# A hybrid decoder step: forget gates by column halves, attention scores in the output banks, one more group turned by DMA

**Trace summary.** How to read it: one execution, slowest core, us unless ns; L and a number is a source line. 1 busy time by engine, 2 the same in 40 slices (tenths; PEclk the granted TensorE clock), 3 DMA queues, 4 the chain that set the end, 5 groups by cost and what they waited for, 6 DMA issues and landing times.

```text
span 905.5 us, 14440 instructions; the slowest of 8 cores (900.1 to 905.5 us)
## 1 busy us (share of the span) xinstructions
PE 863.8 (95%) x4776; PEld 418.8 (46%) x4776; DVE 425.7 (47%) x711; ACT 326.9 (36%) x571; POOL 211.6 (23%) x285
## 2 busy tenths in 40 slices
PE   2998999998999999999999999999999999999996
PEld 1656654443444434454444444444444444444443
DVE  4576438576567657573463312433133421334232
ACT  3466435453545536442143301333023321133311
POOL 5064230654145440743300100001000010000200
PEclk9999999999999999999999999999999999999999
DMA  9999936455273633997899811102124001300011
GB/s 180 178 165 208 172 99 192 112 123 152 82 198 89 151 106 140 168 202 120 147 215 214 144 70 58 60 0 51 70 81 83 1 24 47 117 1 1 12 39 46
DMA packets 84691, 97.72 MB, mean 108 GB/s; under 512 B 39677, under 2 KB 56701, under 8 KB 84604
## 3 DMA queue, kind: packets, MB, share of 16 engines
q1 hardware_dynamic: 69132, 66.10, 26.3%
q0 software_dynamic: 15280, 30.41, 22.1%
q10 hardware_dynamic: 208, 0.30, 0.2%
HBM read 92.34 MB, written 26.11 MB: 131 GB/s over the span
## 4 chain that ended last, share of the span: by engine, by line
PE 84%; DMA 7%; DVE 3%; issue 2%; POOL 2%; ACT 1%; DVEq 0%; POOLq 0%; SPq 0%; ACTq 0%
PE ps L828 24%; PE ps L881 24%; PE ps L406 14%; PE ps L532 6%; DMA arena<-w_in 5%; PE ps L453 5%; PE ps L491 2%; PE ps L476 2%; DMA arena<-xp 2%; PE ps L403 2%; PE ps L404 1%; DVE arena L1513 1%; POOL arena L1909 1%; DVE arena L1330 1%; POOL arena L1850 1%
## 5 line engine op out<-in xcount | busy, mean ns | idle before, releaser
L828 PE MATMUL ps<-arena 128*128 128x512 bf16 x1024 | 222.0, 379 | 0.0
L881 PE MATMUL ps<-arena 128*128 128x512 bf16 x1024 | 221.8, 379 | 0.0
L406 PE MATMUL ps<-arena 128*128 128x512 bf16 x672 | 156.4, 383 | 1.5 <-DVE arena L1465 1.5
L881 PEld LDWEIGHTS ps<-arena 128*128 128x128 bf16 x1024 | 100.1, 98 | 121.0 <-issue 0.4
L828 PEld LDWEIGHTS ps<-arena 128*128 128x128 bf16 x1024 | 100.0, 98 | 121.0 <-issue 0.9
L1721 DVE TENSOR_TENSOR arena<-arena 128x512 bf16<-128x512 f32 x128 | 88.4, 692 | 119.8 <-ACT arena L1251 119.7
L1251 ACT ACTIVATE arena<-ps 128x512 f32<-128x512 f32 x128 | 76.4, 597 | 143.7 <-PE ps L828 136.6
L1847 POOL TENSOR_SCALAR arena<-arena 128x1 f32<-128x1 f32 (+3 forms) x67 | 15.2, 227 | 444.2 <-ACT arena L1264 405.2
L1264 ACT ACTIVATE arena<-arena 128x1024 bf16<-128x1024 f32 (+2 forms) x35 | 36.1, 1031 | 192.6 <-DVE arena L1748 172.0
L406 PEld LDWEIGHTS ps<-arena 128*128 128x128 bf16 x672 | 65.2, 99 | 79.6 <-issue 5.3
L1748 DVE SCALAR_TENSOR_TENSOR arena<-ps,arena 128x1024 f32<-128x1024 f32 x15 | 19.2, 1283 | 117.9 <-PE ps L881 117.9
(11 more groups left out here) (162 smaller groups left out, 839.6 us busy)
## 6 DMA issues: line engine op xcount, KB each, us to landing
arena<-xp SPq DMA_DIRECT2D x32, 512.0 KB, 6.3
arena<-w_in POOLq DMA_DIRECT2D x8, 1024.0 KB, 27.7
x1d<-arena SPq DMA_DIRECT2D x16, 512.0 KB, 4.0
arena<-w_up POOLq DMA_DIRECT2D x8, 1024.0 KB, 16.2
arena<-x1d SPq DMA_DIRECT2D x16, 512.0 KB, 4.4
y_p<-arena SPq DMA_DIRECT2D x15, 512.0 KB, 2.9
h2d<-arena SPq DMA_DIRECT2D x16, 256.0 KB, 2.5
arena<-sth SPq DMA_DIRECT2D x16, 256.0 KB, 4.4
```

Of the source, the lines that this page charges most:

```text
L406: i = h.matmul(ps[:, b, :], lhsT=w, rhs=H[:, k, 0:512], start=(k == 0), stop=(k == 7))
L828: i = h.matmul(ps[:, b, :], lhsT=W[:, k, c:c + 128], rhs=h23[:, k, 0:512] if g == 3 else h2[:, k, :], start=(k == 0), stop=(k == 7))
L881: i = h.matmul(ps[0:rows, b + half, :], lhsT=aT[:, f, 128 * t:128 * t + rows], rhs=wdn[f][:, half * 512:(half + 1) * 512], start=(f == 0), ...
```

**Starting point.**

| | us |
|---|---|
| median of 3 runs | 907.39 (906.05 to 950.29) |
| profiled execution, own time | 907.5 |
| its span (slowest core) | 905.5 (cores 900.1 to 905.5) |
| TensorE (PE) busy | 863.8, 95% of the span |
| VectorE (DVE) busy | 425.7, 47% |
| ScalarE (ACT) busy | 326.9, 36% |
| GpSimd (POOL) busy | 211.6, 23% |
| TensorE on the chain that ended last | 84% of the span |

**Computes.**

```python
h = rmsnorm(x, g_mix); z = h @ w_in                       # 1024 -> u q f i og (512 each), ga gb (1024 each)
pooled = trailing_means(u, windows=(2, 4, 8, 16)) - u      # four channel groups
A = (pooled @ w_pool * pool_scale) @ w_a
f = lb + (1 - lb) * sigmoid(f); k = 1 - f                  # forget gates and keys, 4 heads of 128
S_t = diag(f_t) S_{t-1} + outer(k_t, i_t); o_t = S_t^T silu(q_t)
B = (head_rmsnorm(o) * silu(og)) @ w_b
x = x + (sigmoid(ga) * A + sigmoid(gb) * B) @ w_out
x = x + relu(rmsnorm(x) @ w_up)**2 @ w_down                # 1024 -> 4096 -> 1024
y = rmsnorm(x)
```

**Modification.**

- In group 0 the forget gates are computed for the first 272 columns of all four heads (after three of the five input pieces are turned), then for the other 272, in eight banks; two activations evict each head.
- The input pieces are turned in banks 4 to 7; piece -1 (samples and meta tokens) comes earlier in the order of ScalarE and GpSimd.
- The scores of step k stand in the bank of that step's output (4 or 5) and no longer in one of the banks handed out in turn; the fold of w_a uses banks 5 and 6 for 4 and 5.
- In groups 1 and 2 the pairs of samples come later among the gb and yb units, on all engines.
- In group 3 the keys and three of the four tiles of output rows are turned by DMA, as in groups 1 and 2, and no longer by TensorE.
- The loads of w_up 0 to 3 are issued after the first two steps of group 3's recurrence; those of w_pool and the samples' pool rows wait for later blocks of w_in.

```diff
         def kti(k):
-            return k + 2 if k < 4 else k - 6
+            return k + 2
         def bti(k):
-            return k + 1 if k < 4 else (k + 1) - 3 * (min(k, 11) // 4) if k % 4 == 3 or k > 11 else None
+            return k + 1 if k < 4 else 4 + k // 4
         def bdi(k):
-            n = sum(1 for x in range(4, k + 1) if x < 12 and x % 4 < 3 and x % 2 == k % 2)
-            return 16 * n
+            return 16 * sum(1 for x in range(4, k + 1) if x % 4 < 3 and x % 2 == k % 2)
         def by_dma(k):
-            return 4 <= k < 12
+            return 4 <= k < 16
...
         def _(h):
             def xt(g, t):
                 rows = 32 if t < 0 else 128
-                b, free = banks.one(("xt", g, t), S["hT"], xi(g, t))
-                for f in free:
-                    h.wait_ge(*f)
+                b = banks.home["xt", g, t] = 4 + (xi(g, t) - 1) % 4
+                if xi(g, t) > 4:
+                    h.wait_ge(S["hT"], xi(g, t) - 4)
...
             def f_unit(g, m):
                 if m == 0:
-                    if g == 0:
-                        h.wait_ge(Sw["f"], 16)
-                        h.wait_ge(S["hT"], 5)
-                    else:
-                        h.wait_ge(S["hTs"], g)
-                if g == 0 and m == 2:
-                    h.wait_ge(S["f2_in"], 16)
+                    h.wait_ge(S["hTs"], g)
                 feature(("f", g, m), wf[m // 2], m % 2, g, S["f_mm"], S["sf_"], ci(g, m))
+            def f_first():
+                h.wait_ge(Sw["f"], 16)
+                h.wait_ge(S["hT"], 3)
+                for half in range(2):
+                    for m in range(4):
+                        if half == 0 and m == 2:
+                            h.wait_ge(S["f2_in"], 16)
+                        if half == 1 and m == 0:
+                            h.wait_ge(S["hT"], 5)
+                        for k in range(8):
+                            i = h.matmul(ps[:, 4 * half + m, 0:272], lhsT=wf[m // 2][:, k, (m % 2) * 128:(m % 2 + 1) * 128], rhs=hT[0][:, k, 272 * half:272 * half + 272], start=(k == 0), stop=(k == 7))
+                        if half == 1:
+                            i.then_inc(S["f_mm"], 1)
+                banks.freed = [(S["sf_"], x % 4 + 1) for x in range(6)]
...
                     h.wait_ge(S["obT"], bti(4 * g + 3))
-                    if g in (1, 2):
+                    if g > 0:
                         h.wait_ge(Sob[0], bdi(4 * g + 2))
...
                 h.wait_ge(S["qt"], ci(g, 3))
-                b, free = banks.one(("A", k), S["AT"], k + 1)
-                for f in free:
-                    h.wait_ge(*f)
-                pA = ps[:, b, :].rearrange("p (h n) -> p h n", h=4)
+                if k == 0:
+                    h.wait_ge(*banks.freed[4])
+                if k == 1:
+                    h.wait_ge(S["fold"], 4)
+                if k >= 2:
+                    h.wait_ge(S["ob"], obi(k - 2))
+                if k == 8 or k == 12:
+                    h.wait_ge(S["skv"], 2 * k - 8)
+                pA = pO(k)
...
+                if k == 0:
+                    h.wait_ge(S["foldA"], 4)
...
-                    if gg == 0 and banks.freed[4 + half]:
-                        h.wait_ge(*banks.freed[4 + half])
+                    if gg == 0 and half == 0:
+                        h.wait_ge(*banks.freed[5])
+                    if gg == 0 and half == 1:
+                        h.wait_ge(S["Tst"], 1)
                     if gg > 0:
                         h.wait_ge(S["foldA" if half else "fold"], gg)
-                    h.matmul(ps[:, 4 + half, :], lhsT=wpb[:, gg * 128:(gg + 1) * 128], rhs=wa[:, gg, half * 512:(half + 1) * 512], start=True, stop=True).then_inc(S["fold_mm"], 1)
+                    h.matmul(ps[:, 5 + half, :], lhsT=wpb[:, gg * 128:(gg + 1) * 128], rhs=wa[:, gg, half * 512:(half + 1) * 512], start=True, stop=True).then_inc(S["fold_mm"], 1)
...
-                if g in (0, 3):
+                if g == 0:
                     r_p(4 * g)
                 r_a(g, 2)
...
                 gb_unit(g, 1)
-                if st is not None:
-                    sample_o(st)
                 if g == 3:
                     r_p(16)
                 yb_unit(g, 0)
+                if st is not None:
+                    sample_o(st)
                 gb_unit(g, 2)
                 if st is not None:
                     sample_pv(st + 2)
+                yb_unit(g, 1)
+                if st is not None:
                     sample_o(st + 1)
-                yb_unit(g, 1)
                 gb_unit(g, 3)
+                yb_unit(g, 2)
                 if st is not None:
                     sample_o(st + 2)
-                yb_unit(g, 2)
                 gb_unit(g, 4)
                 if st is not None:
                     sample_pv(st + 4)
+                yb_unit(g, 3)
+                if st is not None:
                     sample_o(st + 3)
-                yb_unit(g, 3)
                 gb_unit(g, 5)
                 yb_unit(g, 4)
+                if st is not None:
+                    sample_o(st + 4)
                 gb_unit(g, 6)
+                yb_unit(g, 5)
+                if st is not None:
+                    sample_o(st + 5)
+                gb_unit(g, 7)
                 if st is not None:
                     sample_pv(st + 6)
-                    sample_o(st + 4)
-                yb_unit(g, 5)
-                gb_unit(g, 7)
-                if st is not None:
-                    sample_o(st + 5)
                 yb_unit(g, 6)
...
-            for m in range(4):
-                f_unit(0, m)
+            f_first()
...
+                if g == 0:
+                    h.activation(out=T1[m][:, 0:272], in_=ps[:, m, 0:272], func=AF.Sigmoid, scale=-1.0)
+                    h.activation(out=T1[m][:, 272:544], in_=ps[:, 4 + m, 0:272], func=AF.Sigmoid, scale=-1.0).then_inc(S["sf_"], 1)
+                    return
                 b = banks.home["f", g, m]
-                h.activation(out=halves(g, T1[m][:, d0(g):544]), in_=wide(g, b), func=AF.Sigmoid, scale=-1.0).then_inc(S["sf_"], 1)
+                h.activation(out=T1[m][:, 32:544], in_=ps[:, b, :], func=AF.Sigmoid, scale=-1.0).then_inc(S["sf_"], 1)
...
+                    h.activation(out=junk, in_=mhalf, func=AF.Sigmoid)
...
             x_sq(0, -1)
             x_sq(0, 2)
+            x_n(0, -1)
             x_sq(0, 3)
-            x_n(0, -1)
...
-                pA = ps[:, banks.home["A", k], :].rearrange("p (h n) -> p h n", h=4)
+                pA = pO(k)
                 h.copy_predicated(out=AT[k % 2], mask=tri.bitcast(U32).unsqueeze(1).to_broadcast([128, 4, 128]), data=pA).then_inc(S["AT"], 1)
...
                     sample_kv(st + 1)
-                yb_ev(g, 0)
-                if st is not None:
-                    sample_kv(st + 2)
-                yb_ev(g, 1)
-                if st is not None:
-                    sample_kv(st + 3)
-                yb_ev(g, 2)
-                if st is not None:
-                    sample_kv(st + 4)
-                yb_ev(g, 3)
-                if g < 3:
-                    hT_scale(g + 1, range(0, 4))
-                if st is not None:
-                    sample_kv(st + 5)
-                yb_ev(g, 4)
-                if g < 3:
-                    hT_scale(g + 1, range(4, 8))
-                if st is not None:
-                    sample_kv(st + 6)
-                yb_ev(g, 5)
-                if st is not None:
-                    sample_kv(st + 7)
-                yb_ev(g, 6)
-                yb_ev(g, 7)
+                for m in range(8):
+                    yb_ev(g, m)
+                    if st is not None and m in (0, 1):
+                        sample_kv(st + 2 + m)
+                    if st is not None and m in (2, 3):
+                        sample_kv(st + 2 + m)
+                    if g < 3 and m in (3, 4):
+                        hT_scale(g + 1, range(4 * m - 12, 4 * m - 8))
+                    if st is not None and m in (5, 6):
+                        sample_kv(st + 1 + m)
...
             load_f(0)
+            x_rs(0, 0)
             load_f(1)
-            x_rs(0, 0)
             load_block("v")
-            for t in (1, -1, 2, 3):
+            for t in (-1, 1, 2, 3):
                 x_rs(0, t)
...
                 k = 4 * g
                 sm(k)
-                if g == 3:
-                    h.wait_ge(S["f_mm"], 16)
-                    load_wup(0)
-                    h.wait_ge(S["v_mm"], 17)
-                    load_wup(1)
                 pool_sums(g, 0)
                 pool_sums(g, 1)
                 pool_sums(g, 2)
                 pool_sums(g, 3)
-                if g == 3:
-                    h.wait_ge(S["u_mm"], 16)
-                    load_wup(2)
-                    h.wait_ge(S["q_mm"], 16)
-                    load_wup(3)
                 sm(k + 1)
                 rstd(k)
+                if g == 3:
+                    h.wait_ge(S["q_mm"], 16)
+                    load_wup(0)
```

(59 more changed lines are left out.)

**Forecast.** The prediction took TensorE to bound the kernel, busy for 863.8 of 905.5 us. Its gains summed to -12.5 us, against about 3 us of waiting for w_down, giving 898 us, between 889 and 908.

**Outcome.** The kernel needs nearly the same time, 0.32% less.

The changed kernel takes 903.84 us (median; 902.0 at the lowest) where the kernel before takes 906.67 on the same chips: a ratio of 0.9968, 95% interval 0.9958 to 0.9978. That is 2.8 us faster, inside the range that was given, but far less than the 9.4 us that were forecast. Medians count every execution; in 3 of these 17 one die ran at a lower granted clock (934 us and more), and the ratios leave such executions out.

The account below looks back on a forecast made before the run.

Parts of the forecast that it names:

- the transposes that leave TensorE in group 3: In group 3, seven sets of four transposes at about 0.2 us each leave TensorE, giving -1.5 us.
- the 3 us that it counted for waiting on w_down: Near 514 us, w_down's last piece comes late behind moved w_up blocks; about 3 us of waiting expected.
- an unlikely way to the other side: w_down's last piece and turned output rows, sharing DMA with w_up, hold TensorE 15 us and more, lowering its clock: 912 us.
- the stretches on both sides of it: DMA full from 361 to 395 us; from 415 to 445 us it has 12 us to spare.
- -5.5 us for waits: Pairs of samples: TensorE's waits of 3.9 us for VectorE's state updates and 2.5 us for ScalarE's casts nearly all end.
- -3 for a slow clock: The gb unit behind the longer gap loses some 1.6 us; group 2 shows the same pattern; -3 us for both.
- The forget gates by halves: At the first forget gate, starting on three of five input pieces ends a 1.7 us wait: -1.5 us.
- the freed banks: Fewer users of the four banks handed out in turn should give 1 us more.
- the 11 us in the forecast sum: Gains outside group 3: first forget gate 1.5 us, sample waits 5.5, slow stretches 3, banks 1.

**Why the prediction was wrong in size.**

**The main cause.** In group 3, the last group of the mixing stage, the change had DMA turn three tiles of output rows that TensorE had turned before, just where w_up, the weights of the next stage, is loaded, and it issued the first four 1 MB blocks of w_up later. This part of the change costs about 7 us: the changed kernel takes 903.84 us, and 896.65 us with all of group 3 as before (907.13 before the change, measured beside it). In the changed kernel the rows are what holds. Each such turn lands in 15.0 us there (the median of three), against 2.4 us in a run that issued w_up behind the rows. VectorE has two row buffers and cannot scale rows into one before the turn out of it has landed; it waits 12.3 us in the profiled execution, and TensorE stands still behind it and then runs part of the time at the lower of its two clocks. Group 3's stage grows from 92.6 to 97.2 us on the median core, and takes 92.0 us with all of it as before.

**The step that failed** is "the transposes that leave TensorE in group 3 ... give -1.5 us". It priced what TensorE loses and put nothing against it for the DMA that takes the work. With the 3 us that it counted for waiting on w_down, the forecast for group 3 was 1.5 us of loss; about 7 us were measured. That the turned rows share DMA with w_up was named, but only as an unlikely way to the other side. The stretch from 395 to 415 us, where VectorE then waited, had a DMA share of 1.06 already before the change; the prediction read the stretches on both sides of it, and found room in the later one.

**The late loads of w_up were read rightly in kind, and hidden.** The prediction expected some 3 us of waiting for the last piece of w_down, which is loaded behind w_up on the same queue. In the changed kernel four of eight cores wait for it, up to 2.5 us; group 3 brings TensorE there late. With the rows alone turned by TensorE again, TensorE came earlier, all eight cores waited 2.5 to 5.8 us, the last stage grew by 5.9 us, and the kernel took 902.4 us. With the loads alone put back nothing waited for w_down and it took 902.7 us (the median of the seven executions below 910 us; 904.6 with three slower ones), since the rows then held it, with turns that landed in 18.7 us. Two obstacles stand in a row, and each alone uses up most of the lead; undoing one shows almost nothing. With both undone and the keys still turned by DMA it took 900.35 us, so half of the 7 us came back. In the traced execution the keys cost nothing in group 3, whose stage was as short as with all of it put back. There 2.4 us were lost at the end of group 0, where the two kernels do not differ. Whether the keys cost something in the other executions is open.

**The samples were counted too high for most cores.** The prediction gave -5.5 us for waits and -3 for a slow clock. On the median core groups 1 and 2 became 4.8 us shorter in all (5.3 with group 3 put back), and some of that is the scores' new bank: a wait of 0.74 us for VectorE in each group is gone. On the core that was slowest before, they became 7.2 us shorter. Two reasons show. The waits for ScalarE's casts did not end: 2.5 us on every core before, 2.8 to 4.9 after. And the slow stretch was read from the slowest core. TensorE's gap in group 1 before, on that core (5) and on core 1, each with the stretch from 200 to 240 us (granted clock third from the end):

```profile
223.31 0.39 PE L656 MATMUL ps<-arena 32*128 32x512 bf16 x2 [1.66 <-DVE arena L1513]
200.00:240.00 40.00, 36.93 (x195) 16.20 (x194) 21.47 (x53) 15.64 (x27) 17.17 (x17) 0.96 0.41 114
...
220.77 0.39 PE L656 MATMUL ps<-arena 32*128 32x512 bf16 x2 [1.58 <-DVE arena L1513]
200.00:240.00 40.00, 36.57 (x200) 16.18 (x198) 23.76 (x54) 16.30 (x29) 14.90 (x14) 1.00 0.39 106
```

Of 16 pairs of core and group only five had the slow stretch, and these took about 1.0 to 1.4 us longer than the rest. They are the five with the longest gaps, 1.65 to 2.20 us; the other eleven had 1.58 to 1.62. Core 5 had it in both groups. After the change the clock is 1.00 in these stretches on all cores.

**The first stage gave more than forecast.** The forget gates by halves start 2.7 us earlier (1.5 forecast), and group 0 is 1.8 us shorter up to its last turned tile (1 us was forecast for the freed banks, over all groups). Then 1.5 us go again, which the prediction did not have: ScalarE waits 4.9 us in the profiled execution (0.6 on the same core before) for the next group's input rows, turned by DMA while weights come in.

All terms outside group 3 came to 10.5 us by the medians (10.0 by the ratio), against the 11 us in the forecast sum. That the total was nearly right is in part luck: the samples gave less and the start more.

**What to carry to other kernels.**

Work that is taken from the busy engine and given to DMA has a price that depends on what else is on DMA in that stretch: read the DMA share there first, and look whether the same transfer elsewhere in the trace was alone. When a late load and a slow transfer can both hold the end, undo them together as well as singly, or each run will seem to clear the other. And take gaps and clock dips from several cores, not from the slowest one alone, before counting them for every group.

**What the runs showed of the hardware.**

- Small turns lose badly against weight loads: the same turn of 128 rows landed in 2.4 us without w_up beside it, and in 15.0 us (18.7 in another run) with it. In the changed kernel, from 380 to 412 us, the queue of the weights moved 4.53 MB in 2278 packets and the queue of the turns, which also carried part of a 256 KB store, 0.53 MB in 1894: nearly packet for packet, at about 2 KB to 280 bytes. The Trainium skill, "DMA: Bandwidth & Descriptors", section "Queues, rings and completion order", says that each DMA engine goes round between the queues that have work, one whole packet at a time. These counts fit that, but no run shows the order on one engine, and the page's packet, of several descriptors, may be a larger unit than the profile's.
- The clock after a gap differed between cores that run the same program: over 200 to 240 us it was 0.96 on three cores, after gaps of 1.66 to 2.03 us, and 1.00 on five, after gaps of 1.58 or 1.59 us.
